# A tensor engine wait on two updated matrices, split: the first product of each level waits for one form, the second for both

**Profile.** How to read it: one execution, slowest core, us unless ns; L and a number is a source line. 1 busy time by engine, 2 the same in 40 slices (tenths; PEclk the granted TensorE clock), 3 DMA queues, 4 the chain that set the end, 5 groups by cost and what they waited for, 6 DMA issues and landing times. The chain is left out here.

```text
span 2682.8 us, 30830 instructions
## 1 busy us (share of the span) xinstructions
PE 2557.9 (95%) x10865; PEld 1547.2 (58%) x10865; DVE 1061.1 (40%) x2302; ACT 667.0 (25%) x1319; POOL 600.1 (22%) x539
## 2 busy tenths in 40 slices
PE   8999999999999999999999989999999999999994
PEld 7547888445666478874444537666755443444441
DVE  1126887103333266650023335556623322322226
ACT  2224444202333221210035532222112111111111
POOL 3017887200000144521121001101110111111110
PEclk9999999999999999999989999999998999999997
DMA  4235655532221233232232121110125799999997
GB/s 136 79 94 147 178 161 164 127 87 58 57 56 56 63 94 94 78 90 78 67 87 63 42 52 27 27 32 2 39 84 204 303 419 414 402 389 403 394 393 293
DMA packets 292214, 404.57 MB, mean 151 GB/s; under 512 B 14434, under 2 KB 253752, under 8 KB 267520
## 3 DMA queue, kind: packets, MB, share of 16 engines
q1 hardware_dynamic: 275136, 366.18, 39.6%
q0 software_dynamic: 15632, 34.44, 4.0%
q10 hardware_dynamic: 1328, 2.38, 0.2%
HBM read 396.20 MB, written 27.71 MB: 158 GB/s over the span
## 5 line engine op out<-in xcount | busy, mean ns | idle before, releaser
L947 PE MATMUL bank<-bring 128*128 128x512 f32 x704 | 303.2, 592 | 0.0
L1694 PE MATMUL bank<-bring 128*64 128x512 f32 (+1 forms) x512 | 234.3, 612 | 18.6 <-issue 17.8
L947 PEld LDWEIGHTS bank<-bring 128*128 128x128 f32 x704 | 133.5, 190 | 166.1 <-issue 165.7
L1008 PE MATMUL bank<-ysq 128*128 128x256 f32 x960 | 213.7, 379 | 0.0
L1008 PEld LDWEIGHTS bank<-ysq 128*128 128x128 f32 x960 | 182.4, 190 | 24.8
L2248 DVE TENSOR_TENSOR xT<-bank,xT 128x512 f32<-128x512 f32 x32 | 22.1, 690 | 362.2 <-PE bank L947 362.1
L1008 PE MATMUL bank<-hT,bring 128*128 128x256 f32 x640 | 144.8, 379 | 2.7 <-issue 2.7
L711 POOL TENSOR_TENSOR ysq<-ysq 128x512 f32<-128x512 f32 x23 | 29.3, 1273 | 509.9 <-ACT ysq L1790 443.7
L1694 PEld LDWEIGHTS bank<-bring 128*64 128x64 f32 (+1 forms) x512 | 79.7, 161 | 104.0 <-issue 104.0
L832 POOL TENSOR_TENSOR ffw<-two,maskT 128x512 f32<-128x512 f32 x40 | 53.0, 1329 | 370.5 <-DVE two L2637 316.1
L720 POOL TENSOR_TENSOR two<-two 128x1024 f32<-128x1024 f32 (+2 forms) x72 | 121.2, 1683 | 62.5 <-ACT two L1810 41.6
(11 more groups left out here) (531 smaller groups left out, 4450.6 us busy)
## 6 DMA issues: line engine op xcount, KB each, us to landing
bring<-f_w_in SPq DMA_DIRECT2D x88, 512.0 KB, 5.2
bring<-exp_w_gate SPq DMA_DIRECT2D x32, 1024.0 KB
bring<-exp_w_up SPq DMA_DIRECT2D x32, 1024.0 KB
bring<-exp_w_down SPq DMA_DIRECT2D x32, 1024.0 KB, 20.9
two<-ada_w SPq DMA_DIRECT2D x24, 1024.0 KB, 5.3
bring<-f_w_down SPq DMA_DIRECT2D x16, 1408.0 KB, 7.1
two<-exp_w_gate SPq DMA_DIRECT2D x16, 1024.0 KB, 10.3
two<-exp_w_up SPq DMA_DIRECT2D x16, 1024.0 KB, 19.8
```

The lines of the kernel that those rows point to most:

```text
L947: mm = pe.matmul(ps[BANKS[stage][n % 4]][:], w[:, k, n % per * P:(n % per + 1) * P], rhs[:, k, :], start=(k == 0), stop=(k == kb - 1))
L1008: mm = pe.matmul(ps[bank][:, 256 * half:256 * half + 256], weights[:, k, :], rhs[:, k, :], start=(k == 0), stop=(k == 3))
L1694: mm = pe.matmul(ps[3][m * h:m * h + m, :].rearrange("p (m n) -> p m n", m=2), hgT[par][:, k, m * h:m * h + m], w, start=(k == 0), stop=(k ...
```

**Starting point.**

| | us |
|---|---|
| median of 3 timed runs | 2684.98 (2684.3 to 2685.8) |
| the profiled execution's own time | 2684.57 |
| its span in the trace | 2682.8 |
| the tensor engine's mean granted clock (1 is full) | 0.981 |

**Reference program.**

```
def wkv7_scan(r, w, k, v, a, b):
    def step(S, inp):
        r_t, w_t, k_t, v_t, a_t, b_t = inp
        Sa = jnp.einsum('bhij,bhj->bhi', S, a_t)
        S = S * w_t[:, :, None, :] + Sa[..., None] * b_t[:, :, None, :] + v_t[..., None] * k_t[:, :, None, :]
        return S, jnp.einsum('bhij,bhj->bhi', S, r_t)
...
    _, ys = lax.scan(step, S0, xs)
```

**Modification.** In the tensor engine's program the wait of the first products on `rw_dt` is one count lower: `Dm` of this head is enough, which is what these products read. The wait for both forms now stands ahead of the second products, which read `DT`. Nothing else differs; the instructions of all other engines and their order stay.

```
                 def beyond_blocks(n, h):
                     pe.wait_ge(s("rw_am"), 10 * i + 2 * (n - 1) + h + 1)
-                    pe.wait_ge(s("rw_dt"), 22 * i + 4 * (n - 1) + 2 * h + 2)
+                    pe.wait_ge(s("rw_dt"), 22 * i + 4 * (n - 1) + 2 * h + 1)
                     for t in range(TT):
                         mm = pe.matmul(ps[h][:, t * P:(t + 1) * P], Am[h][:, t, :], Dm[h][:, t, :],
                                        start=True, stop=True)
...
                 def doubled(n, h):
                     pe.wait_ge(s("rw_xt"), 10 * i + 2 * (n - 1) + h + 1)
+                    pe.wait_ge(s("rw_dt"), 22 * i + 4 * (n - 1) + 2 * h + 2)
                     if n == 1 and h == 0:
```

**Forecast.** The tensor engine was taken to set the time in the recurrence's four passes; 7.5 us from levels 2 to 5 and, with level 1, some 10 us saved gave 2675.2 us, range 2672.5 to 2679.5.

**Effect.** The edit hardly moved the run time (-0.37%).

| | before | after |
|---|---|---|
| median, us | 2684.53 (2680.97 to 2685.8, 6 runs) | 2674.06 (2670.61 to 2676.04, 6 runs) |
| time as a ratio of before | | 0.9963, 95% interval 0.9952 to 0.9973 |
| span of the profiled execution, us | 2682.8 | 2673.3 |
| mean granted clock | 0.981 | 0.979 |

The kernel is faster by 0.37%, about 10 us. The edit adds one line, so what stood at line 1467 is line 1468 after it, and so on; lines up to 1461 keep their numbers.

The account below looks back on a forecast made before the run.

Parts of the forecast that it names:

- The main cause: Recurrence's four passes: head 1's first products wait for VectorE, 9.3 us in levels 2 to 5, 4.7 in level 1.
- Head 0 gives nothing: Head 0's first products in the recurrence: never wait, since its updates end while head 1's second products still run.
- 16 waits of 0.58 us, of which 13 are kept: Head 1's first products, levels 2 to 5: the whole 0.58 us goes each time, 13 x 0.58 = 7.5 us kept.
- The three that come back: Level 4, passes 1 to 3: the transposes' wait grows from 0.25 to about 0.8 us, taking 0.58 back three times.
- Level 1: an add, less what the next products lose: Head 1, level 1, four passes: one add of about 0.65 us goes, 2.6 in all, perhaps a tenth less each.
- No new wait ahead of the second products: Second products: `DT` is ready at 1742.31 and they can't start before about 1742.9, so they don't wait.
- The experts' part: Behind the four passes: what follows, the experts' loads too, should move with them, since their buffers come free there.
- The feared way to slower: The 700 us behind the passes: granted clock 0.02 lower costs 14 us, giving 2689; slower had chance 0.02.

**Why the prediction was right.**

The prediction was about 10 us less, from 2685.0 to 2675.2; the kernel took 2674.06 us, 10.5 less than the kernel before beside it.

**The main cause, shown.** The inverse is held in two forms, `Dm` and `DT`; VectorE updates one right behind the other, and each level's first products read `Dm` alone. The tensor engine reached head 1's first products before both updates were done, and waited for the second of them. After the change it waits for the first, which ends 0.60 us earlier. The stretch of the trace from the first to the last first product (line 1456) of the recurrence went from 304.5 to 294.5 us. With head 1's early start in levels 2 to 5 alone it was 296.8 us, in level 1 alone 302.3 us, and with head 0's early start alone 304.5 us, with a time of 2683.7 us against 2683.9: 7.7 + 2.2 + 0 = 9.9 makes the 10.0 to within the rounding of the starts.

**Head 0 gives nothing, as forecast.** Its updates end while the tensor engine still works on head 1's second products of the level before, so the engine never comes to its wait early: in levels 2 to 5 head 0's first product starts 0.11 us after the product ahead, before the change as after it.

**Levels 2 to 5: 16 waits of 0.58 us, of which 13 are kept.** The forecast was 7.5 us, and 7.7 was measured, 0.59 at each of the 13 places; level 3 of pass 1 went from 6.18 to 5.57 us. That the size fits so well is in part luck. The forecast had `Dm` ready 0.21 us before the tensor engine was free, so that the whole wait goes. The traces show head 1's first product starting 0.15 us after the end of the update that it waits for, before and after the change, and after it 0.25 us behind head 0's last product where 0.11 is the distance in a row: some 0.14 us of the wait is left. What went is the distance between the ends of the two updates, 0.60 us. The forecast left out the 0.15, and it took the tensor engine to be free only at the end of head 0's row, 0.16 us after the next product could have started; the two nearly cancel. At other lengths of the products or the updates they need not.

**The three that come back.** In level 4 of three passes, transposes stand behind the first products and need VectorE's normalised result of the pass before, which does not get ready earlier. Their wait went from 0.25 to 0.84 us and level 4 of pass 1 stayed at 7.07 to 7.08 us, so these three places gave nothing. With the transposes put behind head 0's second products the wait was gone, the stretch fell by 3.2 us more, to 291.3, and the kernel took 2671.5 us, 12.4 less than the kernel before beside it.

**Level 1: an add, less what the next products lose, as forecast.** The forecast was one add of 0.65 us in each of the four passes, 2.6 in all, perhaps a tenth less each; 2.2 was measured, 0.55 each. In pass 1 the wait itself fell from 1.16 to 0.57 us. The products behind it (line 1434) meet a mask that VectorE is just finishing (line 2638), and they start 1.11 us after the first products where it was 1.06, so 0.05 is lost again. The kernel before, then the kernel after:

```profile
1729.78 1.13 PE L1456 MATMUL bank<-ysq,ffw 128*128 128x128 f32 x8 [1.16 <-DVE ysq L2649]
1730.84 1.99 PE L1434 MATMUL bank<-AR,bring 64*128 64x256 f32 x8
```

```profile
1725.12 1.13 PE L1456 MATMUL bank<-ysq,ffw 128*128 128x128 f32 x8 [0.57 <-DVE ysq L2649]
...
1726.23 1.59 PEld L1434 LDWEIGHTS bank<-AR,bring 64*128 64x128 f32 x8 [0.17 <-DVE two L2638]
1726.23 1.99 PE L1434 MATMUL bank<-AR,bring 64*128 64x256 f32 x8
```

The add is what was a little too large in the sum: the two updates end 0.60 us apart, not 0.65.

**No new wait ahead of the second products.** The wait on `DT` moved there and found it ready every time: no row of the profile after names it, the second products start as close behind the product ahead as they did before the change (0.11 us in levels 2 to 5), and with head 0's early start alone, which keeps the added wait instruction in all 40 places, the time did not move (ratio 0.9998, interval 0.9988 to 1.0007).

**What lies behind the passes.** The experts' part was expected to move with the end of the passes. From the last start of the first products to the end it took 2682.8 - 1938.9 = 743.9 us before and 2673.3 - 1927.8 = 745.5 after. The other four variants lie between 741.8 and 745.1, though nothing differs in that part. The feared way to slower, a lower granted clock there worth some 14 us, did not come. From 2000 to 2660 us the clock was 0.96 before and 0.95 after; the mean of the whole execution lay between 0.979 and 0.981 in the six runs of the kernel after and between 0.978 and 0.983 in the 21 runs of the kernel before. Of the six profiled executions the two with 0.95 in that part are the two with the longest part, 745.5 and 745.1 us; the others had 0.96 or 0.97 and 741.8 to 744.1. Whether these 1.6 us are an effect of the closed gaps on the clock or the scatter of single executions stays open.

**What to carry to other kernels.**

A wait on a running count can name more than the instruction reads, as here: write beside each consumer which count its operands need, and put the later count ahead of the instruction that first reads the later operand. What that gives is the distance between the two counts' updates, but no more than the engine's own wait, place by place; and then the next instruction with a wait of its own has to be looked at, because if what it waits for does not move, it takes the gain back.

**What the runs showed of the hardware.**

**The gap closed on the tensor engine made two other engines collide longer.** GpSimd's masks of the two heads (line 832) used to be 0.44 us apart; with the first products back to back they follow each other, and in level 2 a VectorE product of two SBUF operands (line 2606 before, 2607 after) now starts while one of them runs. Timeline of the kernel before, then of the kernel after:

```profile
1735.79 1.27 POOL L832 TENSOR_TENSOR ffw<-two,maskT 128x512 f32<-128x512 f32 x1 [3.52 <-PE bank L1456]
...
1737.12 0.69 DVE L2606 TENSOR_TENSOR ffw<-ffw,ss 128x512 f32<-128x512 f32 x1
...
1737.49 1.45 POOL L832 TENSOR_TENSOR ffw<-two,maskT 128x512 f32<-128x512 f32 x1 [0.44 <-PE bank L1456]
```

```profile
1731.18 2.50 POOL L832 TENSOR_TENSOR ffw<-two,maskT 128x512 f32<-128x512 f32 x2 [3.57 <-PE bank L1456]
...
1732.51 1.72 DVE L2607 TENSOR_TENSOR ffw<-ffw,ss 128x512 f32<-128x512 f32 x1
1734.15 1.28 DVE L2659 TENSOR_TENSOR ysq<-bank,ysq 128x512 f32<-128x512 f32 x2
```

The same product takes 0.69 us when it starts while GpSimd is idle and 1.72 when it starts during a mask. It still takes 0.69 with the early start in level 1 alone or for head 0 alone, and 1.71 in three of its four places with the early start in levels 2 to 5 alone. Before the change the two overlapped too, from 1737.49 to 1737.81, but the product came first, and it was the mask that took longer, 1.45 us instead of 1.27. VectorE's idle time ahead of the next update, 1.43 us before, is used up. The update of head 0 starts 2.11 us after the second products instead of 1.99 in the level behind it. This cost nothing: the level takes 5.58 us there, as it does in pass 0, which has no such product. VectorE's adds of a PSUM and an SBUF operand are not slowed. In level 1 two of them begin while GpSimd's mask runs, and the two take 1.27 us together, as elsewhere:

```profile
1726.33 1.28 POOL L832 TENSOR_TENSOR ffw<-two,maskT 128x512 f32<-128x512 f32 x1 [1.91 <-PE bank L1456]
1726.69 1.27 DVE L2659 TENSOR_TENSOR ysq<-bank,ysq 128x512 f32<-128x512 f32 x2
```

What the Trainium skill says in "SBUF — State Buffer", section "Who interferes with whom", agrees with this: a VectorE instruction with two SBUF inputs contends with a GpSimd instruction that reads SBUF, and one with at most one SBUF input, outside the two-port modes, does not.

**The transposes' wait is in large part this collision.** The VectorE product that the transposes wait for (line 2614 before, 2615 after) has two SBUF operands too. It takes 1.19 us in the three level 4s where it counts, before and after the change, and 0.69 in its fourth place, behind the passes, where no mask runs. The kernel before:

```profile
1748.13 1.27 POOL L832 TENSOR_TENSOR ffw<-two,maskT 128x512 f32<-128x512 f32 x1 [3.19 <-PE bank L1456]
...
1748.76 1.19 DVE L2614 TENSOR_TENSOR ffw<-ffw,ss 128x512 f32<-128x512 f32 x1
```

It ends 0.55 us after the mask (1749.95 against 1749.40), and the product of 1.72 us above ends 0.55 after its mask too (1734.23 against 1733.68): both look as if they waited for the mask to end. Of the transposes' 0.84 us, 0.50 is this lengthening; a kernel that avoids it was not run.

**The same contention holds what is left of level 1's wait.** The add that writes `Dm` of head 1 (line 2649) takes 1.64 us there, against 0.69 for head 0, and it begins while GpSimd's two masks (1721.48 to 1724.42) still run:

```profile
1721.48 2.94 POOL L832 TENSOR_TENSOR ffw<-two,maskT 128x512 f32<-128x512 f32 x2 [3.16 <-DVE two L2638]
...
1723.33 1.64 DVE L2649 TENSOR_TENSOR ysq<-ysq,ident 128x512 f32<-128x512 f32 x1
...
1725.12 1.13 PE L1456 MATMUL bank<-ysq,ffw 128*128 128x128 f32 x8 [0.57 <-DVE ysq L2649]
```

Without the 0.95 us that it takes longer, the remaining 0.57 would not be there; this is read from the rows, and no run shows it.

**A wait on the tensor engine is longer than its row of idle time.** The row counts from the end of the product ahead, 0.28 us after its start, while the next one can start 0.11 after it; up to about 0.16 us of waiting does not show. Taking away the 0.84 us ahead of the transposes gave 1.06: 1.00 for the wait, and 0.05 since the four transposes and what follows them start closer together (0.44 us from the first transpose to the next product instead of 0.49). The waits of 0.58 us were 0.74 long; 0.60 went, and the 0.14 left shows in no row of idle time.
